# A two-layer recurrent decoder step on eight cores: whole-chunk scores, paired LayerNorm sums, state decays on GpSimd, and a new order on every engine

## The chip, the cores and the metric

One Trainium2 chip, all 8 of its cores, one launch. Every core does the same program on its own data and nothing is exchanged between cores. The metric is device time in microseconds of the slowest core, median of the runs.

## The reference, cut to what matters

Two layers. In layer 0 a Mamba-2 SSD mixer and a Griffin RG-LRU mixer run side by side off one input projection; in layer 1 GLA heads and HGRN2 heads do. After each mixer and after each MLP stands a LayerNorm with mean and variance over all 1024 channels. There are 8 prompts of 2048 tokens (with 16 meta tokens ahead as a chunk of their own) and 128 sample sequences of 8 tokens that start from states given as input and return the updated states.

```python
scores = einsum('nbthk,nbshk->nbhts', qv * exp(b - b_ref), kv * exp(b_ref - b))
scores = where(causal, scores, 0.0)             # lower triangle inside a chunk
o_intra = einsum('nbhts,nbshv->nbthv', scores, vv)
# over chunks, and for a sample sequence once, from its given state:
o = einsum('bthk,bhkv->bthv', q_c, s)
s = s * exp(bl_c)[..., None] + einsum('bshk,bshv->bhkv', k_c, v_c)
# after every mixer and every MLP:
x = LN(alpha * x + branch)                      # mean and variance over 1024 channels
branch = square(relu(h @ w1)) @ w2              # the MLP, 1024 -> 4096 -> 1024
```

## The kernel before, in words

Each core takes one prompt (2048 tokens and the 16 meta tokens) and 16 sample sequences (128 tokens). Activations lie with channels on partitions and tokens along the free dimension. The work is cut into **ten passes**: passes 0 to 4 are layer 0, passes 5 to 9 layer 1. Passes 0 to 3 and 5 to 8 hold 512 prompt tokens each, as four chunks of 128; passes 4 and 9 ("last" in the code) hold 144 tokens, the 16 meta tokens and the 128 sample tokens. A pass is a mixer (kinds `dt`, `cv`, `s1`, `s2`, `s3`, `rg1` ... in layer 0; `lr`, `c0a`, `c0b`, `c1` to `c5` in layer 1, in 12 units: 4 GLA heads and 8 HGRN2 heads), the output projection `op`, a LayerNorm (`lsm`, `lnAm`, `lnBm`), the MLP in two halves (`p1`, `p2`), and a second LayerNorm (`lsf`, `lnAf`, `lnBf`). The MLP of one pass runs mixed into the mixer of the next.

**What sets the order.** Nothing is scheduled at build time: the table `ORDER` lists, for each of TensorE, ScalarE, VectorE, GpSimd and the SyncE queue, every item in the order in which the engine does it, and `BANKS` gives each TensorE output its PSUM bank. An item is a kind, a pass, a number and a part; `steps` and `FIXED` say which parts there are. Waits between engines are semaphores (`at(...)`). Each engine does its list strictly in order, so an item that waits holds everything behind it.

**Weights.** They come in float32 in 126 pieces of 1 MB. GpSimd's queue copies each once into a bf16 scratch `wbf` in HBM (`wc`, a casting DMA), and SyncE's queue loads the pieces from there into two rings, `wm_s` (5 slots) for the mixers and `wf_s` (4 slots) for the MLP. So passes 0 and 1 need weights that are still being cast.

**LayerNorm sums.** For the mean, GpSimd casts each of the 8 channel groups of `h` to bf16 (`lsm`/`lsf`, line 2502, tiles `lnxm`, `lnxf`), and TensorE adds all of them up with a matrix of ones (8 matmuls of 512 columns, part "x"). For the variance ScalarE squares each group (`lnqm`, `lnqf`) and TensorE does 8 more (part "s").

**Scores in layer 1.** Per unit, item `c2` part "s" computes for each of the four chunks keys by queries (`ktb` by `qt`) in two matmuls, leaving the corner out that the mask would zero:

```python
mm(PS[b][:, a + 64:a + 128], kt[:, a:a + 128], qt[:, a + 64:a + 128], True, True)
ins = mm(PS[b][0:64, a:a + 64], kt[:, a:a + 64], qt[:, a:a + 64], True, True)
```

VectorE then multiplies by the mask in two instructions (`AT`), which also leave that corner alone.

**Sample states.** Pass 4 updates 8 blocks of SSD state and pass 9 updates 16 blocks of GLA/HGRN2 state, each 128 x 2048 float32 (1 MB). A block is loaded by SyncE's queue into one of two buffers (`si`; `h` in the rows, which is the free half of an activation buffer, and `Sn` or `Sng`), multiplied by its decay and added to a matmul's result by VectorE (`sv`, `su`, line 1931, one instruction for each sequence), and stored (`so`). For the read-out (`c4` of pass 9) TensorE also needs the old state in bf16; it comes by a second, casting load on GpSimd's queue (`sx`, `SbSg<-st_gh`). VectorE makes the masked copies of the keys that the update needs (`bm`, `km`, 128 x 2048).

**Barriers.** Three times the layout of a big shared buffer changes: at passes 4, 5 and 9. `fresh(w, p)` makes an engine wait, before its first mixer item of such a pass, until the old tenants are done. It names TensorE's last `op` item of the pass before (`pe_op`, 3, 7 and so on) among them.

Of the kernel before, what the change touches and what calls it, by code (L numbers as in the profile page):

```python
# [9 lines left out]
ALU = mybir.AluOpType  # L10
# [78 lines left out]
def steps(key, p, i):  # L89
# [50 lines left out]
    if key == "pool_c1":  # L140
        return "b | e0 e" if last else "b | e"
    if key == "act_c2":
        return "k0 k" if last else "k"
    if key == "dve_km":
        return "m" if last else ""
# [16 lines left out]
    if key == "dve_c5":  # L162
        return "g0 g1 y0 y" if gla else "g0 y"
    if key == "pool_ts":
        return "a b" if p <= 5 else ""
# [19 lines left out]
for _s in "mf":  # L185
    FIXED.update({"pool_ls" + _s: "c", "act_ls" + _s: "q", "pe_ls" + _s: "x | s", "act_lnA" + _s: "m t | l e", "dve_lnA" + _s: "v",
                  "dve_lnB" + _s: "d | m", "act_lnB" + _s: "a"})
# [2550 lines left out]
```

## Time and profile before

| | us |
|---|---|
| median of 3 runs (lowest to highest) | 2796.41 (2794.18 to 2801.65) |
| the profiled execution, its own time | 2792.99 |
| its span on the slowest core, core 0 | 2791.1 |
| TensorE busy in it | 2422.4 (87%) |
| VectorE busy | 1826.1 (65%) |
| ScalarE busy | 1638.0 (59%) |
| GpSimd busy | 648.0 (23%) |

The span is the time from the first to the last instruction of the core; the execution's own time is 1.9 us longer. "Busy" counts an engine's instructions and no waiting. TensorE's clock has two levels, 1.2 and 2.4 GHz, and the profile gives the granted share of the higher one over a stretch. "DMA share" is the mean busy share of the core's 16 DMA engines. A row of the wait views has, after the idle time, who ended it.

### The profile page before, as it was taken

Reading aid. Unit: us, or ns where it says so; the run is one execution under the profiler, and the core shown is the slowest. Engines: PE = TensorE matmul, PEld = TensorE weight load, DVE = VectorE, ACT = ScalarE, POOL = GpSimd, SP = SyncE. Lnnn points to the kernel's source line nnn. Section 1 sums busy time; section 2 is a strip of 40 time slices with the busy share of each in tenths; the row PEclk is TensorE's granted clock in tenths of the full one; section 3 lists DMA queues with packets and bytes.
Section 4 is the critical chain, followed back from the end, with each engine's and each line's share of the span. In section 5 each row is a group of like instructions: output and inputs, shape, how many; then the busy total and the mean of one; then the engine's idle time right before and its main releaser. Section 6 shows DMA issues by size and latency. Waiting matters only on the chain.

```text
span 2791.1 us, 52264 instructions; the slowest of 8 cores (2774.0 to 2791.1 us)
## 1 busy us (share of the span) xinstructions
PE 2422.4 (87%) x15116; PEld 1278.2 (46%) x15116; DVE 1826.1 (65%) x3561; ACT 1638.0 (59%) x2927; POOL 648.0 (23%) x954
## 2 busy tenths in 40 slices
PE   4664699899889998798999999999999999989956
PEld 2321254344334443344556555545554555444545
DVE  4774697578676977577677466636565747565673
ACT  2365466555675566426798487727784759554542
POOL 2244133412361235112212111111122002110110
PEclk9886799899999999899999999999999999999978
DMA  9999987776797998787646644445344443589987
GB/s 147 168 152 165 157 168 159 166 182 158 181 205 167 209 196 177 216 238 253 191 167 198 196 137 158 148 126 183 129 137 144 171 138 123 161 251 284 298 288 251
DMA packets 125731, 512.24 MB, mean 184 GB/s; under 512 B 14080, under 2 KB 14608, under 8 KB 116240
## 3 DMA queue, kind: packets, MB, share of 16 engines
q1 hardware_dynamic: 101808, 420.04, 48.4%
q0 software_dynamic: 23648, 88.87, 22.9%
q8 instruction: 132, 2.16, 0.3%
q14 instruction: 143, 1.17, 0.2%
HBM read 552.42 MB, written 111.35 MB: 238 GB/s over the span
## 4 chain that ended last, share of the span: by engine, by line
PE 50%; DMA 15%; DVE 14%; issue 8%; ACT 8%; POOL 3%; another core or an unknown queue 1%; DVEq 1%; ACTq 0%; POOLq 0%; SPq 0%
PE bank L1161 49%; DMA wm_s<-wbf 5%; DMA wf_s<-wbf 4%; DVE xc L1931 3%; DMA wbf<-wts 3%; DVE h L1931 2%; ACT L1510 2%; DVE xc L1928 1%; DVE bp L1934 1%; DVE Sx L1931 1%; DVE h L1923 1%; DVEq L709 1%; POOL Y L2370 1%; DVE Sxg L1931 1%
## 5 line engine op out<-in xcount | busy, mean ns | idle before, releaser
L1161 PE MATMUL bank<-hbx_s,wm_s 128*128 128x512 bf16 (+1 forms) x3040 | 647.0, 363 | 57.5 <-DMA wm_s<-wbf 44.1
L1161 PE MATMUL bank<-hbm_s,wf_s 128*128 128x512 bf16 (+1 forms) x2560 | 520.4, 358 | 26.3 <-DMA wf_s<-wbf 12.4
L1161 PE MATMUL bank<-hid_s,wf_s 128*128 128x512 bf16 (+1 forms) x2560 | 507.7, 353 | 16.3 <-DMA wf_s<-wbf 11.1
L1161 PEld LDWEIGHTS bank<-hbx_s,wm_s 128*128 128x128 bf16 x3040 | 283.5, 101 | 351.8 <-issue 106.5
L1510 ACT ACT_TABLE_LOAD x296 | 379.8, 1283 | 99.3 <-PE bank L1161 63.8
L1161 PEld LDWEIGHTS bank<-hbm_s,wf_s 128*128 128x128 bf16 x2560 | 236.6, 100 | 267.6 <-issue 50.5
L1161 PEld LDWEIGHTS bank<-hid_s,wf_s 128*128 128x128 bf16 x2560 | 231.5, 98 | 256.1 <-issue 35.6
L1512 ACT ACTIVATE rl<-bank 128x512 f32<-128x512 f32 (+1 forms) x320 | 168.2, 532 | 192.2 <-PE bank L1161 172.2
L1161 PE MATMUL bank<-yT_s,wm_s 128*128 128x512 bf16 (+1 forms) x1280 | 249.4, 356 | 32.8 <-POOL yT_s L2370 27.5
L1931 DVE SCALAR_TENSOR_TENSOR h<-h,bank 128x512 f32<-128x512 f32 (+1 forms) x160 | 97.0, 608 | 220.6 <-PE bank L1161 220.2
L1923 DVE TENSOR_TENSOR hid_s<-bank,rl 128x512 bf16<-128x512 f32 (+1 forms) x256 | 148.2, 591 | 130.8 <-ACT rl L1512 117.7
L1931 DVE SCALAR_TENSOR_TENSOR xc<-u,pcol_s,xc 128x512 f32<-128x512 f32 (+2 forms) x288 | 177.1, 615 | 30.9 <-DVE xc L1928 0.5
L1161 PEld LDWEIGHTS bank<-yT_s,wm_s 128*128 128x128 bf16 x1280 | 119.0, 100 | 158.2 <-issue 41.0
L1161 PE MATMUL bank<-wm_s,hbx_s 128*128 128x128 bf16 (+3 forms) x1728 | 145.0, 242 | 0.5 <-DVE h L1931 0.3
L1512 ACT ACTIVATE lnqm<-h 128x512 bf16<-128x512 f32 (+1 forms) x80 | 43.6, 564 | 152.1 <-DVE h L1931 76.6
L1161 PEld LDWEIGHTS bank<-wm_s,hbx_s 128*128 128x128 bf16 (+1 forms) x1728 | 123.7, 99 | 18.8 <-issue 6.2
L2512 POOL CAST ktb<-kf 128x512 bf16<-128x512 f32 (+1 forms) x60 | 41.8, 696 | 295.4 <-DVE kf L1923 199.4
L2370 POOL TENSOR_TENSOR kte<-kf,E 128x512 bf16<-128x512 f32 (+1 forms) x72 | 61.7, 864 | 203.2 <-DVE kf L1923 115.4
L2502 POOL CAST lnxm<-h 128x512 bf16<-128x512 f32 (+1 forms) x80 | 49.5, 632 | 251.8 <-DVE h L1931 133.8
L1928 DVE TENSOR_SCALAR xc<-u,pcol_s 128x512 f32<-128x512 f32 (+1 forms) x96 | 66.4, 691 | 58.6 <-ACT u L1515 33.3
L2506 POOL TENSOR_SCALAR kf<-kf,dcol_s 128x512 f32<-128x512 f32 (+1 forms) x40 | 45.0, 1124 | 234.4 <-ACT lf L1512 231.9
L1931 DVE SCALAR_TENSOR_TENSOR h<-h,dcol_s,bank 128x512 f32<-128x512 f32 (+1 forms) x80 | 53.1, 668 | 65.0 <-PE bank L1161 64.2
(264 smaller groups left out, 3961.8 us busy)
## 6 DMA issues: line engine op xcount, KB each, us to landing
wf_s<-wbf SPq DMA_DIRECT2D x320, 512.0 KB, 5.3
wm_s<-wbf SPq DMA_DIRECT2D x310, 512.0 KB, 6.5
wbf<-wts POOLq DMA_DIRECT2D x126, 512.0 KB, 13.0
h<-hin SPq DMA_DIRECT2D x4, 2048.0 KB, 21.0
hsp<-h SPq DMA_DIRECT2D x4, 2048.0 KB, 12.3
h<-hsp SPq DMA_DIRECT2D x4, 2048.0 KB, 10.3
y_o<-h SPq DMA_DIRECT2D x4, 2048.0 KB, 8.1
h<-st_gh SPq DMA_DIRECT2D x8, 1024.0 KB, 11.0
```

The costliest lines, as they stand in the source:

```text
L709: self.e.wait_ge(sem, v)
L1161: return e.matmul(out, lhsT=lhsT, rhs=rhs, start=start, stop=stop)
L1510: e.preload_act_table_set(TABLES[want])
L1512: return e.activation(out=out, in_=in_, func=func, **kw)
L1923: return e.tensor_tensor(out=out, in0=a, in1=b, op=op)
L1928: return e.tensor_scalar(out=out, in0=a, scalar1=s1, scalar2=s2, op0=op0, op1=op1)
L1931: return e.scalar_tensor_tensor(out=out, in0=a, scalar=s, in1=b, op0=op0, op1=op1)
L1934: return e.tensor_tensor_scan(out=out, data0=d0, data1=d1, initial=init, op0=ALU.mult, op1=ALU.add)
L2370: return e.tensor_tensor(out=out, in0=a, in1=b, op=op)
L2502: e.tensor_copy(out=lnx[s][i % 2][:, 0:n], in_=h_of(p)[:, i, :]).then_inc(me, 1)
L2506: e.tensor_scalar(out=kf, in0=kf, scalar1=dc("noml", i - 4), scalar2=dc("oml", i - 4), op0=ALU.mult, op1=ALU.add).then_inc(me, 1)
L2512: e.tensor_copy(out=V["ktb"][:, :], in_=V["kf"][:, :]).then_inc(me, 1)
```

## The change

Seven things, all in one edit.

- **Scores (`c2`)**: in passes 5 to 8, one matmul of 128 x 128 for each chunk instead of two. 192 matmuls fewer.
- **LayerNorm sums**: GpSimd adds two neighbouring channel groups into one bf16 tile, and TensorE sums 4 of those instead of 8. Over the 20 LayerNorms 160 casts become 80 additions, and 80 matmuls go (64 of 512 columns, 16 of 144).
- **Sample states**: the decay becomes one GpSimd multiplication of the whole 128 x 2048 block, in place; VectorE only adds the matmul results, 4 instructions of 512 columns per block instead of 8 or 16 small ones (96 additions instead of 304 multiply-adds). The block must have been copied (next point) before it is multiplied.
- **bf16 state for the read-out in pass 9**: the 16 casting loads `sx` go; ScalarE copies the loaded block instead (new item `sx` on ScalarE).
- **Masked copies** `bm` (2) and `km` (12) move from VectorE to GpSimd.
- **Barriers**: `fresh` no longer waits for `pe_op`, but for the GpSimd and VectorE items that last used the buffers.
- **New `ORDER` and `BANKS`** for all five lists. ScalarE's table loads go from 296 to 284.

```diff
@@ fresh
             elif p == 4:
-                w.wait_ge(*at("pe_op", 3, 7, "o"))
+                for nm in ("t1", "y0", "y1"):
+                    w.wait_ge(*at("pool_rg2", 3, 3, nm))
+                w.wait_ge(*at("dve_rg2", 3, 3, "c0"))
                 w.wait_ge(*at("dve_rg2", 3, 3, "c1"))
-                w.wait_ge(*at("pool_rg2", 3, 3, "t1"))
...
             elif p == 9:
-                w.wait_ge(*at("pe_op", 8, 7, "o"))
+                w.wait_ge(*at("dve_c5", 8, 11, "y"))
@@ pe_program
-                        mm(PS[b][:, 0:n], onesb, lnx[s][i % 2][:, 0:n], i == 0, i == 7).then_inc(me, 1)
+                        mm(PS[b][:, 0:n], onesb, lnx[s][i // 2 % 2][:, 0:n], i == 1, i == 7).then_inc(me, 1)
...
-                            mm(PS[b][:, a + 64:a + 128], kt[:, a:a + 128], qt[:, a + 64:a + 128], True, True)
-                            ins = mm(PS[b][0:64, a:a + 64], kt[:, a:a + 64], qt[:, a:a + 64], True, True)
+                        ins = mm(PS[b][0:nn, a:a + nn], kt[:, a:a + nn], qt[:, a:a + nn], True, True)
...
-                        w.wait_ge(sem["sx%d" % (s0 % 2)], 16 * (4 + s0 // 2 + 1))
+                        w.wait_ge(*at("act_sx", p, s0, "c"))
@@ act_program
+                elif kind == "sx":
+                    if i >= 2:
+                        w.wait_ge(*at("pe_c4", 9, (i - 2) // 2 if i < 10 else i - 6, "o"))
+                    w.wait_ge(sem["si%d" % (i % 2)], 16 * (4 + i // 2 + 1))
+                    copy(V["SbS"][i % 2][:, :], V["Sn"][i % 2][:, :]).then_inc(me, 1)
@@ dve_program
-                    for j in range(per):
-                        s = q * per + j
-                        seq = s + (8 * (i % 2) if u < 4 else 0)
-                        o = V["Sn"][i % 2][:, s * dv:(s + 1) * dv]
-                        ins = stt(o, o, V["eb"][u % 2][:, 1 + seq:2 + seq], ps(kind, p, i, part)[:, j * dv:(j + 1) * dv], ALU.mult, ALU.add)
-                    ins.then_inc(me, 1)
+                    o = V["Sn"][i % 2][:, q * 512:(q + 1) * 512]
+                    tt(o, o, ps(kind, p, i, part)[:, :], ALU.add).then_inc(me, 1)
@@ pool_program
+                elif kind == "su":
+                    w.wait_ge(sem["si%d" % (i % 2)], 16 * (4 + i // 2 + 1))
+                    w.wait_ge(*at("act_sx", p, i, "c"))
+                    w.wait_ge(*at("dve_c1", p, u, "l"))
+                    o = V["Sn"][i % 2][:, :].rearrange("p (s j) -> p s j", s=m)
+                    c = 1 + (8 * (i % 2) if u < 4 else 0)
+                    tt(o, o, V["eb"][u % 2][:, c:c + m].unsqueeze(2).broadcast_to([128, m, 2048 // m]), ALU.mult).then_inc(me, 1)
...
-                    e.tensor_copy(out=lnx[s][i % 2][:, 0:n], in_=h_of(p)[:, i, :]).then_inc(me, 1)
+                    tt(lnx[s][i // 2 % 2][:, 0:n], h_of(p)[:, i - 1, :], h_of(p)[:, i, :], ALU.add).then_inc(me, 1)
@@ ORDER, one line of ScalarE's list
-ld.0 s2.0.b0 dt.0.d dt.0.te s1.0.d0 s1.0.d1 s2.0.eb dt2.0.t dt2.0.e s2.1.eb cv.0 cv.1 sl.0 cv.2 cv.3 sl.1 bt.0 cv.4 sl.2 bt.1 sl.3 cv.5 cb.0 sl.4 cb.1
+ld.0 s2.0.b0 dt.0.d dt.0.te dt2.0.t dt2.0.e cv.0 cv.1 sl.0 sl.1 cv.2 cv.3 sl.2 z.0 sl.3 cv.4 cb.0 cb.1 sl.4 z.1 cv.5 bt.0 s1.0.d0 s1.0.d1 sl.5 s2.0.b
```

Three places of the order follow. **TensorE, first units of pass 5** (`kte` by the identity is the transpose of the keys, `ktb` by `qt` the scores, `hbx_s` by `wm_s` a projection, `hbm_s` by `wf_s` the MLP). Before:

```order
L1161 MATMUL bank<-wm_s,hbx_s 128x256 x16
L1161 MATMUL bank<-lnqm_74,cb_s 128x144
L1161 MATMUL bank<-lnxm_72,cb_s 128x144
L1161 MATMUL bank<-qt_5_207,ktb_209 128x64
L1161 MATMUL bank<-qt_5_207,ktb_209 64x64
L1161 MATMUL bank<-qt_5_207,ktb_209 128x64
L1161 MATMUL bank<-qt_5_207,ktb_209 64x64
```

and in the change:

```order
L1162 MATMUL bank<-hbx_s,wm_s 128x512 x8
L1162 MATMUL bank<-cb_s,kte_210 128x128 x4
L1162 MATMUL bank<-hbm_s,wf_s 128x144 x8
L1162 MATMUL bank<-hbx_s,wm_s 128x512 x8
L1162 MATMUL bank<-qt_5_207,ktb_209 128x128 x4
```

Eight narrow matmuls that alternate between two shapes have become four of one shape, and the MLP of pass 4 (`128x144`) now stands between the first units.

**VectorE, where pass 4 begins** (`h_1<-h_1,bank` is the `op` item of pass 3, `CB_4`, `bsp` and `rg_Btok_168` the `dt` item of pass 4, `dexp` what TensorE's `dt2` waits for). Before:

```order
L1931 SCALAR_TENSOR_TENSOR h_1_62<-h_1_62,bank 128x512 x5
L1927 TENSOR_SCALAR rg_Btok_168<-CB_4_144,dcol_s 80x144
L1934 SCALAR_TENSOR_TENSOR CB_4_145<-cm_s,rg_Btok_168 80x144
...
L1923 TENSOR_TENSOR th_4_157<-CB_4_145 80x128
L1923 TENSOR_TENSOR h_1_62<-h_1_62,lnmeanm 128x512 x5
L1931 SCALAR_TENSOR_TENSOR lnrstdm<-bank,lnrstdm 128x512
L1923 TENSOR_TENSOR h_1_62<-h_1_62,lnmeanm 128x512 x3
L1931 SCALAR_TENSOR_TENSOR h_1_62<-h_1_62,pcol_s,lnrstdm 128x512 x8
L1927 TENSOR_SCALAR rg_Btok_168<-CB_4_144 32x144
```

and in the change:

```order
L1929 TENSOR_SCALAR rg_Btok_168<-CB_4_144,dcol_s 80x144
L1936 SCALAR_TENSOR_TENSOR CB_4_145<-cm_s,rg_Btok_168 80x144
...
L1925 TENSOR_TENSOR th_4_157<-CB_4_145 80x128
L1933 SCALAR_TENSOR_TENSOR h_0_61<-h_0_61,dcol_s,bank 128x512
L1929 TENSOR_SCALAR rg_Btok_168<-CB_4_144 32x144
L1933 SCALAR_TENSOR_TENSOR rg_Btok_168<-CB_4_144,th_4_157 32x144
L1925 TENSOR_TENSOR dexp_137<-cm_s,CB_4_145 16x16
L1933 SCALAR_TENSOR_TENSOR h_1_62<-h_1_62,bank 128x512 x2
```

The whole `dt` item, `dexp` with it, now stands ahead of the output projection of pass 3 and not behind that pass's LayerNorm.

**GpSimd, where pass 9 begins** (`ktb`, `kte` are the keys' copies that TensorE waits for in each unit). Before:

```order
L2431 DMA SbSg_9_247<-st_gh 128x2048
L2431 DMA SbSg_9_248<-st_gh 128x2048
L2502 CAST lnxm_71<-h_0_61 128x512
L2502 CAST lnxm_72<-h_0_61 128x512
L2512 CAST ktb_239<-kf_219 128x144
L2370 TENSOR_TENSOR kte_240<-kf_219,E_9_222 128x16
L2370 TENSOR_TENSOR kte_240<-kf_219,E_9_222 128x128
```

and in the change:

```order
L2346 TENSOR_TENSOR lnxm_72<-h_0_61 128x512
L2346 TENSOR_TENSOR h_1_62<-h_1_62,eb_9_233 128x2048
L2346 TENSOR_TENSOR Sng_9_250<-Sng_9_250,eb_9_233 128x2048
L2346 TENSOR_TENSOR km_249<-ktok_241,cb_s 128x2048
L2515 CAST ktb_239<-kf_219 128x144
L2346 TENSOR_TENSOR kte_240<-kf_219,E_9_222 128x16
L2346 TENSOR_TENSOR kte_240<-kf_219,E_9_222 128x128
```

The two casting loads are gone; three operations 2048 columns wide stand there now, ahead of the next unit's `ktb` and `kte`.

## Rows read from the trace of the kernel before

**Rows 1.** The page: busy time of the engines; DMA share in 40 slices

```profile
PE 2422.4 (87%) x15116; PEld 1278.2 (46%) x15116; DVE 1826.1 (65%) x3561; ACT 1638.0 (59%) x2927; POOL 648.0 (23%) x954
...
DMA  9999987776797998787646644445344443589987
```

**Rows 2.** Windows: us, busy (x) of each engine, granted clock, DMA share, GB/s

```profile
0.00:350.00 350.00, 203.08 (x930) 93.17 (x931) 216.32 (x374) 157.72 (x246) 111.53 (x169) 0.81 1.00 158
...
1090.00:1380.00 290.00, 246.02 (x1587) 128.63 (x1587) 195.80 (x597) 140.14 (x340) 64.45 (x168) 0.91 0.80 227
1380.00:1540.00 160.00, 145.83 (x1321) 97.42 (x1321) 124.01 (x246) 138.00 (x262) 31.20 (x31) 0.98 0.54 176
1540.00:2450.00 910.00, 887.51 (x5563) 474.18 (x5561) 539.00 (x921) 598.57 (x1017) 135.69 (x167) 1.00 0.47 151
2450.00:2700.00 250.00, 201.38 (x1530) 112.48 (x1527) 158.50 (x381) 127.22 (x263) 35.08 (x65) 0.90 0.94 279
2700.00:2791.00 91.00, 57.68 (x706) 51.13 (x705) 41.05 (x143) 22.71 (x76) 4.88 (x16) 0.86 0.76 262
```

**Rows 3.** Chain that ended last in pass 9: start us, us

```profile
2637.40 14.22 DMA gh_s<-Sng
...
2664.86 15.97 DMA h<-st_gh
```

**Rows 4.** DMA: a queue's packets, MB, share; issues with KB, median us

```profile
q0 software_dynamic: 23648, 88.87, 22.9%
...
h<-st_gh SPq DMA_DIRECT2D x8, 1024.0 KB, 11.0
...
SbSg<-st_gh POOLq DMA_DIRECT2D x16, 512.0 KB, 11.3
...
gh_s<-Sng SPq DMA_DIRECT2D x8, 1024.0 KB, 10.5
```

**Rows 5.** Timeline of TensorE around one unit's scores in pass 6: start, us

```profile
1748.28 1.89 PE L1161 MATMUL bank<-wm_s,hbx_s 128*128 128x128 bf16 x31
...
1750.81 1.18 PE L1161 MATMUL bank<-qt,ktb 128*128 128x64 bf16 x8 [0.40 <-ACT kf L1512]
1751.92 1.25 PE L1161 MATMUL bank<-hid_s,wf_s 128*128 128x512 bf16 x5
```

**Rows 6.** Windows: a stretch of pass 5's mixer

```profile
1400.00:1470.00 70.00, 62.17 (x489) 38.14 (x487) 54.82 (x96) 64.56 (x116) 11.71 (x12) 0.95 0.48 169
```

**Rows 7.** Groups by form: 512-column matmuls of the MLP: busy, mean ns

```profile
L1161 PE MATMUL bank<-hbm_s,wf_s 128*128 128x512 bf16 x2048 | 480.0, 388 | 13.9 <-DMA wf_s<-wbf 6.1 <-ACT hbm_s L1512 4.6 <-ACT ebl L1512 1.3
```

**Rows 8.** GpSimd with two and one inputs, 512 wide; ScalarE's copy

```profile
L2370 POOL TENSOR_TENSOR Y<-ebs,xc 128x512 f32<-128x512 f32 x32 | 44.4, 1391 | 124.8 <-DVE xc L1931 73.3 <-DVE ebs L1931 31.9 <-DVE yT_s L1931 19.5
...
L1515 ACT ACTIVATE vtok<-bank 128x512 bf16<-128x512 f32 x64 | 37.6, 587 | 8.3 <-PE bank L1161 8.3
...
L2484 POOL TENSOR_SCALAR rg_BT<-rg_BT 128x512 f32<-128x512 f32 x8 | 16.8, 2095 | 9.7 <-ACT rg_BT L1512 9.3
```

**Rows 9.** Timelines of TensorE and VectorE where pass 4 begins

```profile
1142.10 0.29 PE L1161 MATMUL bank<-bsp,cb_s 80*128 80x16 bf16 x3
1151.08 0.37 PE L1191 MATMUL bank<-cm_s,rg_Btok 64*16 64x64 f32 x2 [8.68 <-DVE dexp L1923]
...
1127.55 2.19 DVE L1927 TENSOR_SCALAR rg_Btok<-CB,dcol_s 80x144 f32<-80x144 f32 x1 [0.45 <-ACT CB L1512]
...
1150.77 0.16 DVE L1923 TENSOR_TENSOR dexp<-cm_s,CB 16x16 f32<-16x16 f32 x1
```

**Rows 10.** VectorE's state updates and key masks in pass 9, by group

```profile
L1931 DVE SCALAR_TENSOR_TENSOR h<-h,eb,bank 128x128 f32<-128x128 f32 (+1 forms) x96 | 30.7, 386 | 8.1 <-DMA h<-st_gh 4.9 <-PE bank L1161 3.1
L1931 DVE SCALAR_TENSOR_TENSOR Sng<-Sng,eb,bank 128x128 f32<-128x128 f32 (+1 forms) x96 | 30.7, 385 | 0.8 <-DMA Sng<-st_gh 0.5 <-PE bank L1161 0.2
L1923 DVE TENSOR_TENSOR km<-ktok,cb_s 128x2048 bf16<-128x2048 bf16 x12 | 27.4, 2284 | 1.0 <-ACT ktok L1515 1.0
```

**Rows 11.** One line of VectorE: durations min/median/max in ns

```profile
L1928 DVE TENSOR_SCALAR xc<-u,pcol_s x96: 273/543/1655, 45.1 to 1322.5; 128x512 f32<-128x512 f32 x64, 128x16 f32<-128x16 f32 x16, 128x128 f32<-128x128 f32 x16
```

More of the change, by code:

```diff
@@ L304 @@
+p2.15 lsf.7.s lsf.7.x
 """,
     "act": """
[L306 to L309 removed]
@@ L595 @@
+wf.21 wf.22 wf.23 wf.24 wf.25 wf.26 wf.27 wf.28 wf.29 wf.30 wf.31 hs.0 hs.0
 """,
@@ L643, in banks_of @@
     if kind in ("lsm", "lsf"):
-        return [part] if i == 0 else []
+        return [part] if i == (1 if part == "x" else 0) else []
     if kind == "c4":
@@ L2133, in dve_program @@
                     q = "abcd".index(part)
-                    w.wait_ge(*at("act_sv", p, i, "e"))
-                    w.wait_ge(sem["si%d" % (i % 2)], 16 * (i // 2 + 1))
+                    w.wait_ge(*at("pool_sv", p, i, "g"))
                     w.wait_ge(*at("pe_sv", p, i, part))
-                    for c in range(4):
-                        s = 4 * q + c
-                        o = V["Sn"][i % 2][:, s * 128:(s + 1) * 128]
-                        ins = stt(o, o, V["eblS"][:, s:s + 1], ps(kind, p, i, part)[:, c * 128:(c + 1) * 128], ALU.mult, ALU.add)
-                    ins.then_inc(me, 1)
+                    o = V["Sn"][i % 2][:, q * 512:(q + 1) * 512]
+                    tt(o, o, ps(kind, p, i, part)[:, :], ALU.add).then_inc(me, 1)
                 elif kind == "gn":
@@ L2426, in pool_program @@
                 elif kind == "sx":
-                    if p == 4 and i >= 2:
+                    if i >= 2:
                         w.wait_ge(*at("pe_s3", 4, i - 2, "i"))
-                    elif p == 9 and i >= 2:
-                        w.wait_ge(*at("pe_c4", 9, (i - 2) // 2 if i < 10 else i - 6, "o"))
-                    e.dma_start(out=V["SbS"][i % 2][:, :], in_=st_ssdT[i] if p == 4 else st_gh[i]).then_inc(sem["sx%d" % (i % 2)], 16)
+                    e.dma_start(out=V["SbS"][i % 2][:, :], in_=st_ssdT[i]).then_inc(sem["sx%d" % (i % 2)], 16)
                 elif kind == "ts":
@@ L2495, in pool_program @@
                 elif kind in ("lsm", "lsf"):
                     s = kind[2]
-                    w.wait_ge(*(at("dve_op", p, i, "o") if s == "m" else at("dve_p2", p, 8 + i, "o")))
-                    if i >= 2:
-                        w.wait_ge(*at("pe_" + kind, p, i - 2, "x"))
+                    for j in (i - 1, i):
+                        w.wait_ge(*(at("dve_op", p, j, "o") if s == "m" else at("dve_p2", p, 8 + j, "o")))
+                    if i >= 5:
+                        w.wait_ge(*at("pe_" + kind, p, i - 4, "x"))
```

837 lines of the change are left out of this document (418 added, 419 removed), and 32 rows, old and new, of tables (BANKS, FIXED).

## The prediction, made before the changed kernel was run

> **What bounds the kernel now.** I read the totals first, then windows by stage, then timelines where TensorE waits, and last the chain of waits and the DMA table for the sample states.
>
> The totals show TensorE at 2422 us of 2791 [rows 1], so some 369 us are idle. The windows tell where [rows 2]. From 0 to 350 us TensorE works 203 us while the DMA share is 1.00: the weights' casts set the pace, and nothing in this change moves fewer bytes there. From 1540 to 2450 us TensorE is busy 887.5 of 910 us at full clock: here every microsecond of matmul counts. The end, 2450 to 2700 us, is of another kind: TensorE 201 of 250 us, DMA share 0.94, granted clock 0.90 of 2.4 GHz. The chain of waits runs there through load of a state block, its update and its store; its longest pieces are 16.0 us for a load and 14.2 us for a store [rows 3], against medians of 11.0 and 10.5 us [rows 4].
>
> **The change part by part.** All sums are made against the profiled execution, 2792.99 us (span 2791.1 us). It lies 3.4 us below the median of the runs, which I add at the end.
>
> *Scores.* From a unit's first score matmul to the next work TensorE takes 1751.92 - 1750.81 = 1.11 us [rows 5]. The projection ahead of it has 31 matmuls of 128 x 128 in 1.89 us, 0.061 us each, so four whole chunks cost 0.24 us. That saves 0.87 us per unit. Passes 6 to 8 have 36 units, 31.3 us, and I count them in full because TensorE idles only 22.5 of 910 us. Pass 5 has 12, 10.4 us, but there ScalarE is busy 64.6 of 70 us [rows 6], so I count half, 5.2 us. Together **36.5 us**; the bounds are 0 (another engine takes over everywhere) and 41.8.
>
> *LayerNorm sums.* The 64 matmuls of 512 columns that go cost 480.0 / 2048 = 0.234 us each [rows 7], and the 16 of 144 columns by width 0.066 us: 16 us. The 32 of layer 1 (7.5 us) count in full. Of layer 0's 7.5 us a part falls into the first 350 us, where the DMA sets the pace, so I take 3 us. **10.5 us**, bounds 0 and 16. GpSimd exchanges 160 casts for 80 additions. An addition of 512 columns with two inputs is near 1.39 us [rows 8]. It is 648 us busy of 2791 [rows 1], so I cost this at nothing; its cover is that idle time, and a wait of TensorE for `lnxm` would show if it were gone.
>
> *Start of pass 4.* TensorE waits 8.68 us for `dexp`, which VectorE ends at 1150.9 us; the `dt` item of which it is a part began at 1127.6 us and stands behind the output projection and the LayerNorm of pass 3 [rows 9]. In the new order it stands ahead of both. What is late next is TensorE's own work before it, so the wait goes: **8.7 us**. VectorE's projection adds come some 3 us later for it, and LayerNorm with them; I keep 0 as the other bound.
>
> *Barriers.* At pass 5 the mixer could begin before the last `op` of pass 4. The idle time from 1380 to 1540 us is 160 - 145.8 = 14.2 us [rows 2], the upper bound; ScalarE's 138 of 160 us there speaks against most of it. I take **5 us**. At pass 9 the state buffer is held by its old tenant until about the same time, so I take nothing. In pass 4 the sample states' updates need fewer VectorE instructions, in a stretch where TensorE idles 44 of 290 us [rows 2]; **3 us**, bounds 0 and 8.
>
> *The end.* Four things meet. (1) The 16 casting loads go, 8.4 of GpSimd's queue's 88.87 MB, which took 22.9% of the 16 engines' span [rows 4]: 0.229 x 2791 x 8.4 / 88.87 = 60 us of all engines' time. (2) VectorE loses 30.7 + 30.7 us of updates and 27.4 us of masks [rows 10]. It gets 64 additions of 512 columns. They lie between 0.57 us (a quarter of a mask's 2284 ns) and 0.96 us (61.4 / 64), 36 to 61 us. So VectorE gains 28 to 52 us of 158.5. (3) GpSimd gets 16 decays and 12 masks, each 2048 wide: 4 x 1.39 = 5.6 us, or 4 x 2.1 = 8.4 us by the slower operation, which is 512 wide too [rows 8]. I take 5.6, because that operation too has two inputs. (4) The cycle of one state buffer becomes longer. Today it is load, update, store: 16.0 + 61.4 / 16 + 14.2 = 34 us by the chain's longest pieces [rows 3]. New are a copy by ScalarE, 4 x 0.587 = 2.3 us [rows 8], and the decay, 5.6 us, so 42 us. Each buffer is filled eight times, so seven cycles tie the last unit to the first load: +55 us if transfers stay as slow. With the medians of 11.0 and 10.5 us [rows 4] the cycle is 33.3 us, and seven of them are 5 us shorter than now. Less traffic speaks for the medians, so I take **a gain of 5 us**. The bounds are a loss of 55 and a gain of 42: the 48.6 us that TensorE idles from 2450 to 2700 us, less the 2.5% that stay idle even in the middle stage.
>
> *The new order elsewhere* and 12 table loads fewer: 0, with 15 us to both sides, twice what the one wait found was worth.
>
> Sum: 36.5 + 10.5 + 8.7 + 5 + 3 + 5 = 68.7 us. 2793.0 - 68.7 + 3.4 = **2728 us**.
>
> **The rivals.**
>
> *The end gives much more.* DMA engines at 0.94 and VectorE both become free, the clock rises from 0.90, and the end loses 42 us and not 5: 2728 - 37 = 2691 us, with the order's 15 us 2676. For it speaks that all the pieces of the chain are transfers. Against it speaks that the stores must still be made.
>
> *The state cycle becomes the bound.* Transfers keep their lengths, copy and decay come on top: of the 55 us some 35 are left behind other work, 2728 + 5 + 35 = 2768 us. For it speaks that the chain already runs through these buffers; against it, item (1).
>
> *The scores are not on the path.* ScalarE, 598.6 of 910 us, or the order takes back what they free: 2728 + 36 = 2764 us. The idle share of 2.5% speaks against it.
>
> *The change does not do what it says in time:* the parts are right and waits in the new order eat them, so that it ends within 8 us of before, 2796 us.
>
> *Slower: GpSimd's wide operations hold VectorE.* VectorE's `xc`, with inputs in SBUF, takes 543 ns in the median and up to 1655 ns [rows 11], longer by about the length of one GpSimd operation of 1391 ns. If VectorE stands still during all 28 wide operations, their time adds to its own. That is 28 x 5.6 = 157 us beside some 114 us of its own, 271 us where the stage has 250: 21 us lost. At 8.4 us it is 349, 99 us lost: 2728 + 5 + 99 = 2832 us. The kernel is slower than before once the end loses over some 64 us, that is from (250 + 64 - 114) / 28 = 7.1 us for one wide operation. Against it speaks that only a part of VectorE's work has all its inputs in SBUF. The Trainium skill ("SBUF — State Buffer", on the two separate sides) has this as a rule: the two engines share a port pair by an exclusive lock, held for the whole instruction, and the other is fully blocked. By that rule a wide operation blocks VectorE once for long; that 1655 ns agrees with it in size. "GPSIMD Engine Reference" (elementwise cycle accounting) has 4497 ns for 2048 float32 columns on GpSimd against 2293 on VectorE, and by that estimate the 28 operations are 126 us, which would leave VectorE under the stage's 250 us.
>
> **How the numbers follow.** The sum as forecast 0.50; more at the end 0.16; state cycle 0.14; scores hidden 0.09; no gain 0.04; slower by the lock 0.07. The range leaves out the slower case, the unchanged case, and the outermost of the rest: from 2672 (the large gain with the order's 15 us, and 4 for the score and sum bounds) to 2785 (the state cycle with the order's 15 us against it). About 0.3%, 8 us, is what a measurement of this kernel can tell from no change. So faster 0.88, same 0.05 (the case without gain and the margin of the others), slower 0.07.
>
> **What would show it.** Score matmuls 128 x 128, four in about 0.25 us, and the stretch from 1540 us on shorter by 31 to 39 us with the idle share as before. Pass 4's wait for `dexp` gone. GpSimd's `Sng<-Sng,eb` and `km` near 5.6 us each; at 7 or more the slower rival stands. Loads and stores of states nearer to 11 than to 16 us, and a DMA share from 2450 us on clearly under 0.94. I am wrong about the end if TensorE waits there for `h`, `Sng` or the copies more than the 49 us it idles now, and wrong about the scores if TensorE's busy time falls by 40 us while the middle keeps its length.

## The result, and the profile after

The changed kernel takes 2785.98 us in the median (17 runs) where the kernel before takes 2797.06. The ratio is **0.9958, with a 95% interval of 0.9939 to 0.9978**: a gain of some 12 us, clear of the noise, but a sixth of the forecast 68.7 us and just outside the range. In another series of runs the same kernel gave 0.9951 (0.9933 to 0.9970).

The totals of the changed kernel, beside [rows 1]:

```profile
PE 2367.0 (85%) x14844; PEld 1238.4 (45%) x14844; DVE 1828.7 (66%) x3323; ACT 1653.2 (59%) x2931; POOL 783.0 (28%) x896
...
DMA  9999987888799896666876844353645443668887
```

TensorE's busy time fell by 55 us, to 2367.0 us; this execution's span is 2778.9 us, 12 us shorter than that of before. So TensorE is idle for 412 us where it was idle for 369. The parts do take the work away: at the forecast's prices 48 units of 0.87 us and 16 us of sums would be 58 us of TensorE's time. But 43 us of new idle time came with it.

Windows of the changed kernel (columns as in [rows 2]):

```profile
0.00:350.00 350.00, 193.15 (x893) 89.53 (x894) 215.45 (x365) 149.59 (x237) 113.60 (x166) 0.79 0.99 156
350.00:600.00 250.00, 206.82 (x1030) 95.35 (x1029) 181.31 (x298) 139.03 (x219) 88.95 (x116) 0.91 0.81 154
600.00:1090.00 490.00, 449.07 (x2312) 211.71 (x2311) 344.18 (x579) 278.78 (x460) 151.87 (x189) 0.98 0.87 188
1090.00:1380.00 290.00, 232.40 (x1389) 115.86 (x1388) 198.96 (x454) 150.31 (x336) 109.50 (x156) 0.86 0.68 196
1380.00:1540.00 160.00, 150.31 (x1229) 93.95 (x1227) 119.36 (x255) 128.78 (x240) 37.37 (x43) 0.98 0.69 195
1540.00:2450.00 910.00, 870.01 (x5668) 468.86 (x5666) 571.86 (x984) 628.90 (x1072) 151.46 (x141) 0.99 0.50 154
2450.00:2700.00 250.00, 220.59 (x1793) 125.88 (x1792) 163.16 (x293) 149.47 (x290) 127.51 (x81) 0.94 0.87 285
2700.00:2779.00 79.00, 44.70 (x546) 37.28 (x543) 34.39 (x100) 28.31 (x83) 2.69 (x5) 0.87 0.72 242
```

and two windows of before that lie between those of [rows 2]:

```profile
350.00:600.00 250.00, 234.01 (x1174) 109.69 (x1173) 172.34 (x278) 142.18 (x228) 85.07 (x109) 0.96 0.80 169
600.00:1090.00 490.00, 446.87 (x2321) 211.47 (x2318) 379.05 (x626) 311.47 (x501) 180.08 (x231) 0.98 0.82 184
```

From 350 to 600 us TensorE worked 234.0 us before and 206.8 us now, and the granted clock fell from 0.96 to 0.91. From 1090 to 1380 us it is 232.4 against 246.0 us [rows 2]. From 2450 to 2700 us it is 220.6 against 201.4 us, the other way, with the DMA share down from 0.94 to 0.87.

Windows compare stretches of time, not of work. The following table does the second. I gave each item of TensorE's list its columns at 2.4 GHz, one in a cycle, left the sums of the means out, counted a whole chunk's scores as one matmul in every kernel, and noted when each of the cores had done so much work (median over the cores whose trace lacks no matmul, of one execution). The whole list is 2110 us of such work. Where exactly an item is taken to end moves the times by up to 8 us and the lags by up to 5, so smaller differences mean nothing.

```
work done     before   change   lag      what happens there
100 us         266.6    261.7    -5      mixer of pass 0 done
200 us         412.5    444.5   +32
300 us         528.4    580.4   +52      mixer of pass 1 done
800 us        1118.2   1165.4   +47      first units of pass 4
1000 us       1406.7   1469.9   +63      first units of pass 5
1100 us       1544.3   1584.1   +40
1900 us       2432.2   2453.6   +21      first units of pass 9
2110 us       2776.7   2764.1   -13      end
```

Read by its differences: the first 300 us of work lose 52 us, the next 500 gain 5, pass 4 loses 16, the start of pass 5 gains 23, the middle gains 19, the end gains 34. The forecast had the first two near nothing and all of the gain in the middle.

### The profile page after: what moved, and what is told of

Read it like the earlier page. It is cut to its first block, busy times and chain, and to the rows that moved or that the text cites. A ratio compares the mean times of both kernels' runs of the same rounds, so it can differ in the third digit from the quotient of the medians.

```text
span 2778.9 us, 51153 instructions; the slowest of 8 cores (2764.9 to 2778.9 us)
## 1 busy us (share of the span) xinstructions
PE 2367.0 (85%) x14844; PEld 1238.4 (45%) x14844; DVE 1828.7 (66%) x3323; ACT 1653.2 (59%) x2931; POOL 783.0 (28%) x896
## 4 chain that ended last, share of the span: by engine, by line
PE 54%; DVE 16%; DMA 9%; issue 9%; ACT 9%; POOL 2%; DVEq 1%; another core or an unknown queue 0%; ACTq 0%; SPq 0%; POOLq 0%
PE bank L1162 54%; DVE xc L1933 4%; DMA wf_s<-wbf 3%; DMA wm_s<-wbf 3%; ACT L1507 2%; DMA hbx_s<-hsp 2%; DVE xc L1930 1%; DVE h L1933 1%; DVE Sx L1933 1%; DMA wbf<-wts 1%; DVE h L1925 1%; DVE bp L1936 1%; DVEq L708 1%; ACT dec L1509 1%; DVE gs L1933 1%
## 5 line engine op out<-in xcount | busy, mean ns | idle before, releaser
L1162 PE MATMUL bank<-hbx_s,wm_s 128*128 128x512 bf16 (+1 forms) x3040 | 640.0, 362 | 38.7 <-DMA wm_s<-wbf 25.2
L1162 PE MATMUL bank<-hbm_s,wf_s 128*128 128x512 bf16 (+1 forms) x2560 | 512.1, 355 | 28.5 <-DMA wf_s<-wbf 16.2
L1933 DVE SCALAR_TENSOR_TENSOR xc<-u,pcol_s,xc 128x512 f32<-128x512 f32 (+2 forms) x288 | 193.1, 671 | 30.9 <-DVE xc L1933 0.7
L2346 POOL TENSOR_TENSOR lnxm<-h 128x512 bf16<-128x512 f32 (+1 forms) x40 | 45.9, 1150 | 263.6 <-DVE h L1933 238.3
L2346 POOL TENSOR_TENSOR lnxf<-h 128x512 bf16<-128x512 f32 (+1 forms) x40 | 49.6, 1242 | 173.5 <-DVE h L1933 167.6
L1936 DVE TENSOR_TENSOR_SCAN bp<-cm_s,lf 128x512 f32<-128x512 f32 (+1 forms) x60 | 67.3, 1122 | 36.0 <-ACT lf L1509 33.0
```

The source lines that it names most:

```text
L1162: return e.matmul(out, lhsT=lhsT, rhs=rhs, start=start, stop=stop)
L1933: return e.scalar_tensor_tensor(out=out, in0=a, scalar=s, in1=b, op0=op0, op1=op1)
L1936: return e.tensor_tensor_scan(out=out, data0=d0, data1=d1, initial=init, op0=ALU.mult, op1=ALU.add)
L2346: return e.tensor_tensor(out=out, in0=a, in1=b, op=op)
```

## The experiments

All ratios are to the kernel before, run in turns on the same chip. The kernel before is not equally fast in every series of runs: it took 2779.7 us in the first series of experiments (old order for pass 0, up to pass 1, up to pass 3, and the scores given back in the change) and 2797 to 2801 us in all the others. Nothing shows that the other kernels of the first series were faster there too. Three of them have the change's order and parts from 1000 us of work to the end, and that part took 1294 to 1299 us in their traces as in both of the change. So the ratios of the first series may be too high by up to 0.007, or 20 us. For these four I give the comparison with the change by the ratios and by the times, which for the change are 2785.98 us. In the kernels whose order is mixed, each engine's list follows the order of before up to the point that it can reach when TensorE stands at the item named, and from there the rest of the new list. TensorE's banks come along.

**Old order for pass 0.** Edit, on each of the five lists (here the rule for it):

```diff
-list = order of the change
+list = order of before, up to TensorE's dt.0 of pass 1
+     + order of the change, without what is done already
```

> The changed kernel, with the order of before on every engine up to TensorE's first item of pass 1, and the new order from there. Theory A (the 50 us are lost in pass 1, where the new order keeps the MLP of pass 0 out of the mixer): both orders have done the same work when pass 1 begins, so nothing comes back, 2786 us within 8. Theory B (the new order of pass 0 itself, with its later scalar waits, sets everything back): 2735 to 2750 us. Theory C (the weights' casts set the pace of the first 500 us in either order): 2786 us.

Measured 0.9994 (0.9974 to 1.0015), 2775.74 us. By the ratios it is 10 us slower than the change, by the times 10 us faster; in its trace the work of 300 us is done only some 3 us earlier. Next to nothing of the 52 us comes back, and theory B falls.

**Old order up to pass 1**, and **up to pass 3**: the same with TensorE's first item of pass 2, and of pass 4.

> The changed kernel, with the order of before up to TensorE's first item of pass 2. Theory A: the loss of 32 to 67 us between 350 and 530 us comes back and is kept to the end, 2730 to 2745 us. Theory B: the same as its own run with the order of pass 0 alone. Theory C: 2786 us, since the order is not the limit. A fourth case, that later stages swallow what is gained (transfers or another engine wait anyway), gives 2760 to 2786 us.

> The changed kernel, with the order of before up to TensorE's first item of pass 4. Theory A: the same gain as with the order of before up to pass 2, and no more than 8 us beside it, since the two orders keep their distance of 50 us from 600 to 1100 us: 2725 to 2745 us. Theory B or C: as those runs.

Measured **0.9949** (0.9929 to 0.9969), 2765.9 us, and **0.9849** (0.9824 to 0.9874), 2739.9 us. The first surprised me: it is the fourth case of what I expected, and theory A's 2730 to 2745 us were not reached. In its trace the work of 300 us is done at 529 us, as before: what the new order loses there is won back. But at 400 us of work it is at 684.6 us where before is at 639.5, and the lag of 45 us is there again, one pass later. The lists agree with one reason: in the new order 36 of the 48 items of pass 0's MLP stand inside the mixer of pass 2, and here only 7 are left for it. Only with the old order in passes 0 to 3 does the gain last: 30 us faster than the change by the ratios, 46 us by the times. Theory C falls with it: the casts are the same in all of them.

**The MLP behind the mixer.** This asks for the cause directly, in the kernel before.

```diff
 TensorE's list, mixer of pass 1 (p1.n is the MLP of pass 0)
-s3.1.i s2.2.e s3.0.y p1.0 z.2 p1.1 z.3 s1.3.g0 s1.3.g1 s3.1.y s1.2.x p1.2 s2.3.e p1.3 s2.2.u p1.4
+s3.1.i s2.2.e s3.0.y z.2 z.3 s1.3.g0 s1.3.g1 s3.1.y s1.2.x s2.3.e s2.2.u cv.8 ...
```

The same is done on the other engines and in SyncE's loads; the few items of pass 2 that stood there moved behind too. Counting items of the MLP of pass 0 (48 of them) that stand in TensorE's list ahead of the mixer's last item: 37 before, 6 in the change, none here.

> The kernel before with one piece of its order turned round: on every engine, and in SyncE's loads, the MLP of pass 0 stands behind the mixer of pass 1 and no longer inside it. Theory A (the change lost its 50 us because the mixer of pass 1 runs without an MLP to fill its waits): 35 to 60 us slower than before, 2832 to 2858 us, all of it lost between 350 and 600 us. Theory I (what counts is some other difference of the two orders): within 15 us of before.

Measured **1.0277** (1.0250 to 1.0304), 78 us slower, more than theory A's 60. By the count of work all of it is lost by 300 us, the end of pass 1's mixer. Its window:

```profile
350.00:600.00 250.00, 185.35 (x831) 82.91 (x829) 136.58 (x219) 120.05 (x189) 73.59 (x85) 0.84 0.56 126
```

TensorE works 185 of 250 us; it was 234 before and 207 in the change. The DMA share fell as well, to 0.56, since the MLP's weights are loaded later too; no wait of TensorE for a transfer stands among those of this stretch. What it waits for in the mixer are short things, few of which are left when MLP matmuls stand between. TensorE's waits from 350 to 530 us (us in total, times, longest), before:

```profile
PE bank L1161 <- POOL MT L2479: 3.2, 1, 3.2
...
PE bank L1161 <- DVE MT L1923: 0.6, 1, 0.6
```

and in the change:

```profile
PE bank L1162 <- POOL MT L2453: 11.7, 4, 4.9
PE bank L1162 <- DVE MT L1925: 7.2, 5, 2.8
PE bank L1162 <- POOL yT_s L2346: 6.0, 1, 6.0
```

and with the MLP behind the mixer:

```profile
PE bank L1203 <- POOL MT L2521: 10.9, 6, 3.0
PE bank L1203 <- DVE xdte L1965: 10.5, 5, 4.7
```

**Old order up to pass 4**, and **to pass 8**.

> The changed kernel with the order of before up to TensorE's first item of pass 5; the GpSimd items that are new in pass 4 (decays and masks) stand some 8 us ahead of the place where TensorE begins the state's products. Theory E (in passes 3 to 4 the new order loses again, as the 20 us between 800 and 850 us of work suggest): 15 to 20 us faster than with the order of before up to pass 3, ratio to before about 0.979. Theory F (the 20 us there come from GpSimd's wide operations, which stand in this kernel too): the same, ratio 0.985.

> The changed kernel with the order of before up to TensorE's first item of pass 9, and the new order only there. Theory G (the new order of layer 1 loses half of what the scores and sums free, as TensorE's idle time there rose from 22 to 45 us of 910): some 20 us faster than with the order of before up to pass 4, ratio about 0.972. Theory H (the new order of layer 1 is as good, and another engine ends the waits): the same as that kernel, or slower, because the start of pass 5 is again bound by ScalarE in the old order and costs 20 us.

Measured **0.9831** (0.9814 to 0.9848) and **0.9870** (0.9853 to 0.9887). The first lies between theories E and F. The count of work says more. From 800 to 1000 us of work, which is pass 4, the cores took some 290 us before, 305 in the change and with the old order up to pass 3, but 320 here. So the old order isn't the better one for pass 4 once GpSimd has the wide operations, and theory E falls: the loss there came with these operations or with another part of the change, not with the new order as such.

The second has the old order in passes 5 to 8 as well. The old order of layer 1 is 11 us slower than the new one, so theory G falls and H stands: in that kernel the work from 1000 to 1100 us takes 134 us, near before's 138, and in the kernels with the new order there 114. The start of pass 5 is where the new order is better, by 20 us.

**Decays of pass 4 on VectorE again**, in the kernel with the old order up to pass 4.

```diff
@@ dve_program, kind "sv"
-                    w.wait_ge(*at("pool_sv", p, i, "g"))
+                    w.wait_ge(*at("act_sv", p, i, "e"))
+                    w.wait_ge(sem["si%d" % (i % 2)], 16 * (i // 2 + 1))
                     w.wait_ge(*at("pe_sv", p, i, part))
-                    tt(o, o, ps(kind, p, i, part)[:, :], ALU.add).then_inc(me, 1)
+                    for c in range(4):
+                        s = 4 * q + c
+                        o = V["Sn"][i % 2][:, s * 128:(s + 1) * 128]
+                        ins = stt(o, o, V["eblS"][:, s:s + 1], ps(kind, p, i, part)[:, c * 128:(c + 1) * 128], ALU.mult, ALU.add)
+                    ins.then_inc(me, 1)
@@ GpSimd's list
-sv.0 ... sv.7
```

> As the kernel with the old order up to pass 4 (0.983 of before), but with the decays of pass 4 on VectorE again (32 times four multiply-adds), GpSimd's eight wide multiplications of that pass gone. Theory F (GpSimd's in-order decays cost pass 4 the 24 us that it lost against before): 15 to 24 us faster than that kernel, ratio 0.975 to 0.978. Theory E (they cost nothing, the loss there is of order): 0.981 to 0.985.

Measured **0.9768** (0.9734 to 0.9802), 18 us faster than with them on GpSimd, as theory F had it, and the fastest kernel of all: 65 us under before. Pass 4's work takes some 300 us in it, 10 more than before; where these 10 are lost was not tried. With the decays on GpSimd, TensorE's waits from 1100 to 1350 us hold

```profile
PE bank L1205 <- ACT ebs L1552: 14.5, 3, 9.8
...
PE bank L1235 <- DVE dexp L1968: 8.7, 1, 8.7
```

and GpSimd's groups there

```profile
L2389 POOL TENSOR_TENSOR Sn<-Sn,eblS 128x2048 f32<-128x2048 f32 x4 | 14.4, 3609 | 24.0 <-ACT eblS L1552 24.0
L2389 POOL TENSOR_TENSOR h<-h,eblS 128x2048 f32<-128x2048 f32 x4 | 14.4, 3606 | 8.4 <-DMA h<-st_ssd 8.4
```

GpSimd stands still for 24 us in front of decays that wait for `eblS`, with the casts and products of the mixer queued behind them. With the decays on VectorE the waits are

```profile
PE bank L1234 <- DVE dexp L1967: 8.7, 1, 8.7
PE bank L1204 <- ACT ebs L1551: 5.9, 3, 4.5
```

That the decays on GpSimd cost 18 us is shown; why is not, because the edit takes away two things at once. The other is that VectorE stands still beside wide GpSimd operations. In the trace with the decays on GpSimd, VectorE's instructions that overlap a wide one in pass 4 take together 16 us more than the medians of their groups, and with the decays on VectorE 2 us. The changed kernel has 22 us there. Its longest case, VectorE's and GpSimd's timelines:

```profile
1283.69 3.91 DVE L1933 SCALAR_TENSOR_TENSOR xc<-u,pcol_s,xc 128x128 f32<-128x128 f32 x1
...
1283.82 3.61 POOL L2346 TENSOR_TENSOR Bm<-Btok,cb_s 128x2048 bf16<-128x2048 bf16 x1
```

**Does this hold for the changed kernel's own order?** The decays can't be taken away there: ScalarE's new order writes the next `eblS` ahead of the sums of the last block. So they are doubled.

```diff
@@ pool_program, kind "sv"
-                    tt(o, o, V["eblS"][:, 0:16].unsqueeze(2).broadcast_to([128, 16, 128]), ALU.mult).then_inc(me, 1)
+                    tt(o, o, V["eblS"][:, 0:16].unsqueeze(2).broadcast_to([128, 16, 128]), ALU.mult)
+                    e.drain()
+                    e.tensor_copy(out=V["Sn"][i % 2][:, :], in_=V["Sn"][i % 2][:, :]).then_inc(me, 1)
```

> The changed kernel with one more GpSimd operation of 128 x 2048 behind each of the 8 decays of pass 4, 3.6 us each, 29 us of GpSimd in all. Theory F (GpSimd's wide operations are on the path of pass 4 in the new order too): 12 to 29 us slower than the changed kernel, ratio 0.9995 to 1.006. Theory N (the new order leaves room for them, and the 16 us there are of order): within 6 us of it, 0.993 to 0.998.

Measured 0.9986 (0.9973 to 1.0000). That is 8 us over the change, between the two theories: a third of the 29 us added is felt. How much of the 16 us lost around pass 4 the decays cost in the new order stays open.

**Scores given back.**

```diff
-                        ins = mm(PS[b][0:nn, a:a + nn], kt[:, a:a + nn], qt[:, a:a + nn], True, True)
+                        if last:
+                            ins = mm(PS[b][0:nn, a:a + nn], kt[:, a:a + nn], qt[:, a:a + nn], True, True)
+                        else:
+                            mm(PS[b][:, a + 64:a + 128], kt[:, a:a + 128], qt[:, a + 64:a + 128], True, True)
+                            ins = mm(PS[b][0:64, a:a + 64], kt[:, a:a + 64], qt[:, a:a + 64], True, True)
```

> The changed kernel with the two score matmuls for each chunk given back in passes 5 to 8 (192 matmuls more), all else as it is. Theory A (the scores gave what the start-to-start times say, and the loss is elsewhere): 31 to 42 us slower than the changed kernel, 2817 to 2828 us. Theory D (the scores are not on the path, so that they are the missing gain): 2786 to 2796 us.

> The kernel with the old order up to pass 4, the decays of pass 4 on VectorE and the rest as in the change (0.977 of before), with the two score matmuls for each chunk given back. Theory O (the order of layer 1 decides how much of the scores' 0.8 us per unit is kept, and the new one keeps nearly all): 36 to 43 us slower than that kernel, ratio 0.990 to 0.992. Theory P (half of it is lost in any order): 20 to 28 us slower, 0.984 to 0.987.

And the one matmul for each chunk made alone, in the kernel before:

> The kernel before with the one edit that each chunk's scores are one matmul of 128 x 128 (192 matmuls fewer); order, banks and everything else of before. Theory A (each unit costs 0.87 us less on TensorE's path): 31 to 42 us faster than before, ratio 0.985 to 0.989. Theory D (hidden behind ScalarE in the old order): within 10 us of before.

Measured 1.0109 (1.0084 to 1.0134) in the change, 2810.72 us, which is 42 us above the change by the ratios and 25 by the times; 0.9870 (0.9847 to 0.9893) in the fastest kernel, 28 us above it; and **0.9915** (0.9900 to 0.9929) alone, 24 us under before. All three put the scores on the path, so theory D falls. But the last is under theory A's 31 us too, and the second is theory P's: about 0.6 of the 42 us arrive in any order, and theory O falls. The first ratio is of the first series, and the traces of these two kernels have 30 us between them, so 25 to 30 us are the better reading of it than 42. A unit's scores in the changed kernel, TensorE's timeline:

```profile
1738.08 0.39 PE L1162 MATMUL bank<-qt,ktb 128*128 128x128 bf16 x4
1738.31 1.95 PE L1162 MATMUL bank<-wm_s,hbx_s 128*128 128x128 bf16 x32
```

From start to start that is 0.23 us. Over the 36 units of passes 6 to 8 on six cores each, the mean to the next item is 1.12 us before, 0.32 in the kernel with the scores alone and 0.29 in the change. So 0.80 to 0.83 us per unit go where the matmuls stand, and 0.5 to 0.6 us per unit reach the end. Where the rest goes is shown only in part. Small waits grow: in the kernel with the scores alone TensorE waits 6.3 us for GpSimd's `kte` and 5.3 us for ScalarE's `Sbg` from 1600 to 2430 us, against 4.0 and 2.6 before.

**The casting loads of pass 9 given back.**

```diff
@@ pool_program, kind "sx"
-                    if i >= 2:
+                    if p == 4 and i >= 2:
                         w.wait_ge(*at("pe_s3", 4, i - 2, "i"))
-                    e.dma_start(out=V["SbS"][i % 2][:, :], in_=st_ssdT[i]).then_inc(sem["sx%d" % (i % 2)], 16)
+                    elif p == 9 and i >= 2:
+                        w.wait_ge(*at("pe_c4", 9, (i - 2) // 2 if i < 10 else i - 6, "o"))
+                    e.dma_start(out=V["SbS"][i % 2][:, :], in_=st_ssdT[i] if p == 4 else st_gh[i]).then_inc(sem["sx%d" % (i % 2)], 16)
@@ pe_program, kind "c4", and pool_program, kind "su"
-                        w.wait_ge(*at("act_sx", p, s0, "c"))
+                        w.wait_ge(sem["sx%d" % (s0 % 2)], 16 * (4 + s0 // 2 + 1))
...
-                    w.wait_ge(*at("act_sx", p, i, "c"))
@@ ScalarE's list
-sx.0 ... sx.15
@@ GpSimd's list
+sx.0 ... sx.15, each ahead of its decay
```

> The changed kernel with the 16 casting loads of pass 9 given back on GpSimd's queue, in place of ScalarE's copies; a load is issued when the read-out before it is done. Theory J (the end got 33 us shorter because 60 us of transfers went): 15 to 35 us slower than the changed kernel, ratio 1.001 to 1.008. Theory K (the shorter end comes from the work moved off VectorE and from the order): 0.992 to 0.998.

Measured **1.0086** (1.0059 to 1.0112), 37 us slower than the change, slightly more than theory J's 35. Theory K falls. By the count of work the stretch from 1900 us on takes 38 us more than in the change, and some 5 us more than before: the rest of the change does not make the end shorter by itself. Its window, and the queues, loads and stores beside those of the change in another series:

```profile
2450.00:2700.00 250.00, 190.24 (x1394) 104.82 (x1391) 143.87 (x243) 108.15 (x235) 113.34 (x79) 0.87 0.92 265
```

```profile
q0 software_dynamic: 23648, 88.87, 23.8%
...
h<-st_gh SPq DMA_DIRECT2D x8, 1024.0 KB, 8.3
Sng<-st_gh SPq DMA_DIRECT2D x8, 1024.0 KB, 9.3
...
gh_s<-h SPq DMA_DIRECT2D x8, 1024.0 KB, 12.2
gh_s<-Sng SPq DMA_DIRECT2D x8, 1024.0 KB, 9.8
```

The change:

```profile
q0 software_dynamic: 21344, 80.48, 21.6%
...
h<-st_gh SPq DMA_DIRECT2D x8, 1024.0 KB, 8.2
Sng<-st_gh SPq DMA_DIRECT2D x8, 1024.0 KB, 8.6
...
gh_s<-h SPq DMA_DIRECT2D x8, 1024.0 KB, 6.1
gh_s<-Sng SPq DMA_DIRECT2D x8, 1024.0 KB, 6.0
```

With 8.4 MB more, the median store takes 10 to 12 us and not 6, while the state's own loads stay within 1 us. TensorE's work from 2450 to 2700 us falls from 220.6 to 190.2 us. Its waits for transfers from 2450 to 2760 us include

```profile
PE bank L1204 <- DMA wm_s<-wbf: 16.3, 6, 5.6
...
PE bank L1204 <- DMA SbSg<-st_gh: 9.6, 2, 6.3
```

that is, for weights and for the casting loads themselves, where the change waits 12.9 us for weights. One rival is that the loads, back in GpSimd's list, hold what stands behind them. It finds little support: GpSimd waits there only 4.4 us for a read-out before it can issue one.

**The decays of pass 9 doubled**, the same edit as in pass 4, in kind "su".

> The changed kernel with one more GpSimd operation of 128 x 2048 (a copy of the block onto itself) behind each of the 16 decays of pass 9, some 3.6 us for each, 58 us of GpSimd in all. Theory L (the cycle of a state buffer, or the lock on VectorE, is near the bound): 15 to 50 us slower than the changed kernel. Theory M (there is room on GpSimd and in the cycle): within 8 us of it.

Measured 0.9994 (0.9979 to 1.0009), 11 us slower than the change. Of 58 us more on GpSimd a fifth is felt, near theory M and a little over its bound.

**The change once more**, for comparison on one chip.

> The changed kernel once more, as it is, on the chip of the next three. All theories: 0.994 to 0.998 of before. It is here so that the others can be compared with it on one chip.

Measured 0.9951.

## Why the prediction was wrong, point by point

**The new order elsewhere: "0, with 15 us to both sides".** This step failed, and it is by far the largest part of the 58 us by which 2728 us missed the measured 2786. The new order costs 52 us up to the end of pass 1's mixer. It stays behind by that through pass 3, and giving passes 0 to 3 their old order returns 30 us at the end by the ratios (0.9849 against 0.9955, the mean of the change's two), 46 us by the times. The cause is shown: the mixer of layer 0 is a chain of short steps over four engines, and the MLP of the pass before fills TensorE's waits in it. In the old list 37 of its 48 items stand inside, in the new one 6, and moving all 37 out of the old list costs 78 us. I had compared the lists at the three places where I expected something. Counting the MLP's items between two mixer items over the whole list would have told it ahead of any run, and the rows for a price were there: a stretch of mixer alone (0 to 350 us, 203 of 350 us busy, though with the casts at work) beside a mixed one (887.5 of 910).

**Pass 4.** I counted 3 us of gain for fewer VectorE instructions and weighed GpSimd's wide operations in pass 9 alone. In the old order the eight decays on GpSimd cost 18 us, either because GpSimd waits for `eblS` in order and holds what is behind, or because VectorE stands still beside wide operations; the two were not separated. The wait for `dexp` is gone in the new order, as forecast. But it stands unchanged at 8.7 us in the fastest kernel, so its removal was no large thing. The forecast for pass 4 was a gain of 8.7 and 3 us, and the stretch lost 16.

**Scores: 36.5 us.** The mechanism was right; the size on TensorE too (0.80 to 0.83 us per unit for 0.87). Of it 24 us arrive alone and 25 to 30 in the newer orders. "In full because TensorE idles only 22.5 of 910 us" was too generous: small idle says that little was waited for at the old pace, not at a pace 3% faster (31.3 of 910 us). In the work table the middle (1100 to 1900 us of work) gains 18.5 us with the scores alone.

**LayerNorm sums: 10.5 us.** Not measured by itself. The fastest kernel is 65 us under before, and 28 us of that are the scores; how the other 37 divide among the sums, the end, the start of pass 5 and losses elsewhere is known only by the count of work.

**Barriers: 5 us.** The start of pass 5 gained 23 us, but the barrier is only what allows it: with the old order there (to pass 8) 4 of them are left. Giving the wait back in the new order can't be tried, since TensorE's own list has the first units ahead of the `op` item that it would wait for.

**The end: a gain of 5 us.** This term was too small: 34 us were gained. The transfers became shorter than the medians of 11.0 and 10.5 us that I used. The groups of the changed kernel, beside [rows 4], [rows 8] and [rows 10]:

```profile
q0 software_dynamic: 21344, 80.48, 21.7%
...
h<-st_gh SPq DMA_DIRECT2D x8, 1024.0 KB, 8.4
...
gh_s<-Sng SPq DMA_DIRECT2D x8, 1024.0 KB, 6.1
```

```profile
L2346 POOL TENSOR_TENSOR km<-ktok,cb_s 128x2048 bf16<-128x2048 bf16 x12 | 43.4, 3621 | 24.8 <-PE bank L1162 21.9 <-ACT ktok L1512 2.9
...
L2346 POOL TENSOR_TENSOR h<-h,eb 128x2048 f32<-128x2048 f32 x8 | 28.9, 3610 | 18.9 <-ACT SbSg L1512 18.8
...
L1512 ACT ACTIVATE SbSg<-h 128x2048 bf16<-128x2048 f32 x8 | 15.2, 1902 | 2.5 <-DMA h<-st_gh 2.5
```

```profile
L1925 DVE TENSOR_TENSOR Sng<-Sng,bank 128x512 f32<-128x512 f32 x32 | 20.6, 680 | 1.8 <-PE bank L1162 1.6
L1925 DVE TENSOR_TENSOR h<-h,bank 128x512 f32<-128x512 f32 x32 | 20.3, 680 | 4.9 <-PE bank L1162 3.1 <-POOL h L2346 1.8
```

With loads of 8.4 us, a copy of 1.9, a decay of 3.6, four additions of 0.68 (2.7) and a store of 6.1 a buffer's cycle has 22.7 us of pieces, not 33 to 42. The other bound, the 42 us of the rival "the end gives much more", was the better guess; the reason lay in the text as item (1), 60 us of all engines' time, and giving the loads back costs 37 us. What I took for the stores' own length was in part made by the casting loads. For the shorter loads that is not shown: they stay at 8.3 and 9.3 us with the casting loads back.

**The rivals.** The state cycle didn't become the bound, and the kernel did not become slower: wide operations take 3.6 us, half of the 7.1 us from which that was forecast. The mechanism is visible, though. VectorE's multiply-add `xc<-u,pcol_s,xc` (min/median/max ns) in the change:

```profile
L1933 DVE SCALAR_TENSOR_TENSOR xc<-u,pcol_s,xc x288: 233/750/3910, 44.4 to 1370.4; 128x512 f32<-128x512 f32 x96, 128x16 f32<-128x16 f32 x32, 128x128 f32<-128x128 f32 x16
```

The median of 750 ns is over three shapes and doesn't fit the worst case, which is the 128 x 128 one shown above in pass 4: it ends within 0.2 us of GpSimd's `Bm`, where the median of the two small shapes together is 350 ns from 1180 to 1290 us. Three more of the group take 3451 to 3632 ns, each beside a decay. In the kernel before none takes over 2307 ns. This agrees with what the Trainium skill says ("SBUF — State Buffer", the two separate sides) of the exclusive lock of the two engines' shared port pair, held for a whole instruction. In those three the GpSimd operation begins first, as that sentence has it; in the longest one VectorE's record begins 0.13 us ahead, which does not fit it. At the end the 28 operations are 28 x 3.6 = 101 us, and VectorE's instructions that overlap them take together some 32 us more than the medians of their groups, not 101. The doubling in pass 9 shows that a fifth of more would be felt. The rival that came nearest is "waits in the new order eat them". It had 0.04, and its time 2796 us; it should have had far more, given five rewritten lists of which I had looked at three places. That the result lies only 1 us outside the range is luck: a loss of 52 us that the sum did not have met 29 us more gain at the end, and some 13 more at the start of pass 5, than it had.

## What to carry to other kernels

When a change rewrites an order, read the whole order before costing the parts: for each stretch, how much independent work stands between the steps of its critical chain. A part's gain on the busiest engine need not arrive in full even where that engine is 97% busy (24 to 30 of 42 us here). And a transfer removed from a stretch with a DMA share of 0.94 also shortens its neighbours: 8.4 MB less were worth 37 us. The fastest kernel found here takes the change's parts and its order from pass 5 on, but the old order of layer 0 and the old place of pass 4's decays: 0.977 of before, 2734.96 us. By the times the kernel with the old order up to pass 3 lies within 5 us of it.

## What was not expected of the hardware

A GpSimd multiplication of 128 x 2048 float32 takes 3.6 us, where four of 128 x 512 take 5.6 us by [rows 8]. The two are not the same operation, as the wide one repeats its second input along the columns; why it is the cheaper was not tried. While such an operation runs, a VectorE instruction that usually takes under 0.4 us can take 3.9. Copying a 128 x 2048 block with ScalarE takes 1.90 us and not four times 0.587. A store of 1 MB took 9.7 and 10.5 us in the median before (from the two buffers), 6.0 to 6.5 in the change, and 9.8 and 12.2 us when 16 casting loads of 512 KB were put back on another queue beside it.
